# Half a weight chunk requested as three groups of rows instead of one transfer

**Profiler page.** One profiled execution on the slowest core, in us unless ns is written; L12 is line 12 of the kernel. 1 busy time (PEld: TensorE's weight loads), 2 busy tenths in 40 slices (PEclk: granted clock), 3 DMA queues, 4 the chain that ended last, 5 costly groups with the idle time before them and its releaser, 6 DMA issues.

```text
span 1079.2 us, 13387 instructions
## 1 busy us (share of the span) xinstructions
PE 1060.6 (98%) x5770; PEld 445.8 (41%) x5771; DVE 356.0 (33%) x574; ACT 151.4 (14%) x301; POOL 11.1 (1%) x27
## 2 busy tenths in 40 slices
PE   9999999999999999999999999999999999999996
PEld 7888663333333333333333333333333333333332
DVE  4376443333322233332222233323232232233223
ACT  2121143101111101111111111011111101101112
POOL 1000010000000000000000000000000000000001
PEclk9999999999999999999999999999999999999998
DMA  8875969999999999999999999999999999999995
GB/s 303 293 281 210 408 210 386 421 426 426 429 426 433 430 431 431 431 431 432 428 431 432 432 431 431 427 430 438 429 428 429 433 433 430 423 429 427 423 410 187
DMA packets 45836, 431.58 MB, mean 400 GB/s; under 512 B 5040, under 2 KB 20692, under 8 KB 26192
## 3 DMA queue, kind: packets, MB, share of 16 engines
q1 hardware_dynamic: 45120, 430.49, 95.4%
q10 hardware_dynamic: 656, 0.22, 0.1%
HBM read 427.10 MB, written 3.48 MB: 399 GB/s over the span
## 4 chain that ended last, share of the span: by engine, by line
PE 77%; DMA 21%; issue 0%; DVE 0%; ACT 0%; POOL 0%; POOLq 0%; DVEq 0%
PE bank L1061 35%; DMA ring_all<-in_w_up 18%; PE bank L1080 13%; PE bank L739 9%; PE bank L1133 5%; PE bank L1035 4%; DMA ring_all<-in_w_down 3%; PE bank L849 2%; PE bank L1072 2%; PE bank L1043 2%; PE bank L1053 1%; PE bank L1127 1%; PE bank L686 1%; PE bank L1140 1%; PE bank L857 1%; DMA ring_all<-in_w_in 1%
## 5 line engine op out<-in xcount | busy, mean ns | idle before, releaser
L1061 PE MATMUL bank<-ring_all,work 128*64 128x512 f32 x2040 | 483.5, 600 | 7.4 <-DMA ring_all<-in_w_up 7.3
L1061 PEld LDWEIGHTS bank<-ring_all,work 128*64 128x64 f32 x2040 | 134.2, 136 | 254.5 <-issue 242.3
L1080 PE MATMUL bank<-ring_all,work 128*64 128x512 f32 x992 | 225.8, 596 | 0.7 <-DMA ring_all<-in_w_down 0.6
L1940 DVE TENSOR_TENSOR h_tok<-h_tok,bank 128x1024 f32<-128x1024 f32 x62 | 75.7, 1221 | 220.5 <-PE bank L1133 220.5
L1080 PEld LDWEIGHTS bank<-ring_all,work 128*64 128x64 f32 x992 | 68.3, 137 | 129.5 <-issue 125.9
L739 PE MATMUL bank<-work,ring_all 128*128 128x264 f32 x384 | 87.0, 387 | 0.3 <-DMA ring_all<-in_w_in 0.3
L1910 DVE TENSOR_TENSOR work<-bank,bias_up 128x1024 f32<-128x1024 f32 x32 | 39.2, 1224 | 121.2 <-PE bank L1072 121.2
L739 PEld LDWEIGHTS bank<-work,ring_all 128*128 128x128 f32 x384 | 72.4, 190 | 12.7 <-DMA ring_all<-in_w_in 0.7
L1133 PE MATMUL bank<-work 64*128 64x512 f32 x248 | 70.0, 641 | 0.0
L1927 DVE TENSOR_TENSOR work<-work 128x512 f32<-128x512 f32 x32 | 22.2, 693 | 106.3 <-ACT work L1500 106.2
L1484 ACT ACTIVATE work<-bank 128x264 f32<-128x264 f32 x32 | 12.5, 390 | 312.0 <-PE bank L1053 312.0
(11 more groups left out here) (251 smaller groups left out, 546.6 us busy)
## 6 DMA issues: line engine op xcount, KB each, us to landing
ring_all<-in_w_up SPq DMA_DIRECT2D x40, 4096.0 KB, 33.2
ring_all<-in_w_down SPq DMA_DIRECT2D x20, 4096.0 KB, 34.2
ring_all<-in_w_up SPq DMA_DIRECT2D x33, 2048.0 KB, 14.5
ring_all<-in_w_down SPq DMA_DIRECT2D x15, 2048.0 KB, 16.7
ring_all<-in_w_up SPq DMA_DIRECT2D x29, 1024.0 KB, 9.8
ring_all<-in_w_down SPq DMA_DIRECT2D x18, 1024.0 KB, 11.4
ring_all<-in_w_in SPq DMA_DIRECT2D x13, 1024.0 KB, 5.9
ring_all<-in_w_out SPq DMA_DIRECT2D x4, 1024.0 KB, 11.7
```

Of the source, the lines that this page charges most:

```text
L1061: mm = pe.matmul(bank[half * CAP:(half + 1) * CAP, up_bank(n) + b, :].rearrange("q (k p) -> q p k", k=KT), x, src[half][:, b * 512:(b + 1) ...
L1080: mm = pe.matmul(bank[half * CAP:(half + 1) * CAP, Y, :], av[:, 2 * i + k, :], src[:, k * D + half * 512:k * D + (half + 1) * 512], start= ...
L1940: tt(rows, rows, bank[:, b:b + 2, :], ALU.add).then_inc(comb_added, 1)
```

**Timings so far.**

| what | before |
|---|---|
| time, median of 3 runs (lowest to highest) | 1081.42 us (1080.95 to 1081.8) |
| the profiled execution: its time | 1080.99 us |
| the profiled execution: its span | 1079.2 us |
| PE (TensorE matmul) busy | 1060.6 us, 98% |
| DMA queue of the loads, share of 16 engines | 95.4% |
| HBM read, mean rate | 427.10 MB, 399 GB/s over the span with the writes |
| idle of PE before up matmuls, on transfers | 7.3 us over the whole run |
| idle of PE before down matmuls, on transfers | 0.6 us over the whole run |

**Computes.**

```python
def expert_block(args):
    xb, e = args
    h = xb @ w_up[e] + b_up[e]
    h_glu = jnp.minimum(h[:, :D_FF], SWIGLU_LIMIT)
    h_lin = jnp.clip(h[:, D_FF:], -SWIGLU_LIMIT, SWIGLU_LIMIT)
    act = h_glu * jax.nn.sigmoid(SWIGLU_ALPHA * h_glu) * (h_lin + 1.0)
    return act @ w_down[e] + b_down[e]
```

**Patch.** The load of the first half of chunk 184 (the first 1 MB of the last expert's `w_up`) is issued as three transfers by rows: the 64 even rows; 51 odd rows (1, 3, ..., 101); 13 odd rows (103, 105, ..., 127). The two odd parts signal a new semaphore, for which TensorE waits beside the old one. The bytes, the buffer and the place in the order of loads are as before.

```diff
             def half_signal(s):
...
+            odd_rows_in = sem("odd_rows_in")
...
+            BY_ROWS = LAST - 8
...
+                    if s == BY_ROWS:
+                        half, rows_of = ring(s)[:, 0:2 * FF], chunk_src(stream[s])[:, 0:2 * FF]
+                        sp.dma_start(half[0:P:2], rows_of[0:P:2]).then_inc(half_in[s % RING], 16)
+                        sp.dma_start(half[1:102:2], rows_of[1:102:2]).then_inc(odd_rows_in, 16)
+                        sp.dma_start(half[103:P:2], rows_of[103:P:2]).then_inc(odd_rows_in, 16)
+                        fill(s, slice(2 * FF, 4 * FF), landed[s % RING])
+                        continue
                     if s in halved:
                         fill(s, slice(0, 2 * FF), half_in[s % RING])
                         fill(s, slice(2 * FF, 4 * FF), landed[s % RING])
...
                     if half == 0 and s in halved:
                         r, count = half_signal(s)
                         pe.wait_ge(half_in[r], count)
+                        if s == BY_ROWS:
+                            pe.wait_ge(odd_rows_in, 32)
```

**Forecast.** The prediction took the kernel near its end to be bound, only just, by its weight stream. Landings 0.9 us earlier would cut TensorE's idles as much, moving 1081.4 to 1080.5 us, range 1079.4 to 1082.2 us.

**After the run.** Run time stayed within half a per cent, up by 0.38%.

The kernel became slower: 1085.33 us (1083.97 to 1086.49) against 1081.42 us (1080.27 to 1081.9), the median of seven runs each; the ratio is 1.0038, 95% interval 1.0026 to 1.0049.

A forecast was written before the change was run, and what follows sets the result against it.

The forecast's parts named there:

- bound by the stream of weights: Near the end: waits hang on the first part of the last w_down until 1057 us, then TensorE works nearly unbroken.
- the gain to be had: Before 1057 us: about all that better transfers can give in this stretch, 1.9 us; waits before chunk 184 aren't touched.
- three idles of TensorE on transfers: Before 1057 us: TensorE idle for 0.56, 0.56 and 0.79 us; together they lose 0.9 us.
- moving rows between engines leaves each engine at 26.3 GB/s: Chunk 184's recut rows: 0.31 us per 8 KB row; thirteen engines 0.9 to 1.2 us earlier, three some 4.2 us later.
- a few engines, likely three, are ahead: Near the end: a few DMA engines lead by some microseconds and run dry; share falls to 0.85 at 1050 to 1052 us.
- all later landings come 0.9 us earlier: After the recut load: landings 0.9 us earlier if the three heavier engines are those ahead, by 4 us or more.
- Its way to a slower time: Landings up to 1057 us: heavier engines lack the lead, up to 3.3 us later than hoped, about 1083.8 us; slower by over 0.2%: 0.10.
- The gain that the prediction hoped for: At the kernel's end: TensorE's idles shrink and the end moves by 0.9 us, from 1081.4 to 1080.5 us.

**Why the prediction was wrong.**

**The main cause.** The first half of the chunk is 64 even and 64 odd rows. With the odd 64 asked for as 51 and 13, every DMA engine became slow: from 1020 to 1030 us all 16, fully busy, moved 260 instead of 417 GB/s, and a packet of 8 KB took 567 ns (median, 1021 to 1027 us) instead of 312 ns. The stream lost 4.9 us by the rates of 1010 to 1040 us, the last weights came later, and the median time rose by 3.9 us. With the odd 64 rows left as one transfer beside the even 64 the kernel took 1081.51 us, the time of before, so the cut into 51 and 13 rows is what cost.

Why such a cut is slow is shown on a split into two equal halves, where it is the writes into SBUF: partitions 0 to 63 and 64 to 127 took 1087.8 us; with the addresses read changed to every second row it was still 1088.41 us; with the partitions written changed to even and odd, and the addresses read kept, 1081.57 us. For the cut into 51 and 13 rows the same cause is argued, not shown: it had the same signs, and reading the 51 rows from addresses 8 KB instead of 64 KB apart left the time at 1084.69 us and the rate of 1020 to 1030 us at 265 GB/s. No run kept the stream fast with transfers of 51 and 13 rows, whichever partitions they wrote; with adjoining rows (64, 51 and 13) the kernel took 1089.68 us. So the uneven shares may have a part of their own in it.

**Which partitions a transfer writes.** The Trainium skill, page "SBUF — State Buffer", section "Door 1: The DMA port swizzle", states that the partitions are reached through 16 ports of 8 partitions each, and that partitions 0 to 63 reach only eight of them. The runs bear this out in direction: of the four splits into equal halves, the two with a slow stretch write partitions 0 to 63 in one transfer, and the two that write every second partition, which by that map reach all ports, keep 419 GB/s. By a port limit alone, an estimate from the page's eight ports and this trace's 421 GB/s, the two halves would have lost 2.5 us; they lost 7.2 us by the rates of 1010 to 1040 us, so the map fits which splits are slow, and not how much they lose. The Trainium skill, page "DMA: Bandwidth & Descriptors", section "The descriptor swizzle", states that in a transfer of 128 partitions each engine writes one port of its own. The same page of the Trainium skill, section "Why a DMA increments its semaphore by 16 and not by 1", states that a transfer uses the largest number of engines up to 16 that divides its rows, the lowest-numbered ones. By these, an estimate, 51 rows are 17 for each of three engines, and those engines leave their own ports for others'. No record of the trace names the engine of a packet, so the runs here don't show that step directly.

**Step by step.**

- The prediction took the kernel near its end to be bound by the stream of weights, only just. Right: in the profiled execution the start of the last down matmuls moved from 1057.08 to 1062.10 us, by 5.0 us. Some 1 us of that was there since the first 100 us of the execution, ahead of the change; the rest goes with the 4.9 us that the stream lost.
- It put the gain to be had at 1.9 us, three idles of TensorE on transfers (0.56, 0.56 and 0.79 us; the last is on a line of its own and comes on top of the 0.6 us that the table of the time before gives for down matmuls). They shrank to 0.16 us, but because TensorE itself had been held up before them.
- It held that moving rows between engines leaves each engine at 26.3 GB/s, 0.31 us for a row of 8 KB. This is the step that failed. The rate of an engine was taken to be its own, whatever the others do: at 260 GB/s over 16 busy engines it was 16.3 GB/s, 0.50 us for such a row, and from 1021 to 1027 us not one packet of 8 KB took less than 535 ns.
- It held that a few engines, likely three, are ahead by some microseconds. They were more: in the kernel before, eight of the 16 were on rows of the changed chunk or a later one at 1020 us, while the last row of the chunk before it began at 1023.01 us. Near the end the share falls to 0.71 from 1051 to 1052 us, the worth of 4.6 idle engines; after the change that dip is 0.84 (1056 to 1057 us).
- It held that all later landings come 0.9 us earlier. The landing that ends the wait for the last down matmuls came at 1062.0 instead of 1057.0 us.
- Its way to a slower time was three engines that finish late, 1083.8 us. That sum is too small by its own terms: three engines 4.2 us late, with no lead to use up, make 1081.4 + 4.2 = 1085.6 us. That this lies beside the measured 1085.33 us is luck, as the mechanism was another: TensorE's long wait, 4.48 us, was for a chunk asked for before the changed one (in the issues that began at 976.35 us, against 987.99 us), and a split with as many rows in each of two transfers (low and high) was slower still.
- It left out what a stall does to TensorE. After 4 us with next to no matmul the granted clock was 0.50, the lower of its two levels, and 16 matmuls took 5.35 us instead of 3.65 us, 1.7 us more. Most of the new delay stayed. When the ups went on, at 1035.70 us, TensorE was 8.1 us behind the kernel before (1027.59 us); at the last down matmuls it was 5.0 us behind, since the idles further on had nearly vanished. That end was set by the stream.

**What stays open.** The gain that the prediction hoped for, 0.9 us, may be there beneath the loss. Count the bytes landed and the start of the last down matmuls against the kernel before, each from where its execution stood at 1008 to 1014 us. Where 51 and 13 rows were used, that start moved less than the stream: 3.9 us for 4.8 us lost in the changed kernel, 3.6 for 4.6 with the 51 rows read from nearer addresses, 8.1 for 9.0 with adjoining rows, 0.9 to 1.0 us less each time. With two equal halves it did not: 7.3 for 7.1 us (low and high), 7.7 for 7.9 us (with every second row read), and within 0.3 us of each other where nothing was lost (even and odd rows). These are single executions, and no kernel had the uneven shares without the slow stretch, so it isn't shown. Of the 51 and the 13 rows, neither was run alone. Uneven shares on partitions that no other engine writes weren't tried.

**What to carry to other kernels.**

The rows of a transfer decide not only how much each DMA engine gets but which partitions the engines write at the same time; before a load is recut, compare the rate (GB/s) beside the busy share of the transfers in the stretch around it, since a share of 1.00 at 260 instead of 417 GB/s is packets that each take longer, not engines without work. If a load of 128 rows has to be cut in two by rows, cut it into even and odd rows (1081.51 us) and not into low and high ones (1087.8 us). When a stream is the bound, the first price to ask for is what a change does to the rate of everything that is in flight beside it, chunks asked for earlier too.

**What the runs showed that was not expected.**

- The way in which 1 MB of a stream of 431.58 MB is cut by rows slowed all 16 engines for about 10 us and cost 3.9 us in the changed kernel, and 6.6 us when it was cut into low and high halves. The 1.05 MB take only 2.5 us to move at 421 GB/s. Engines still on a chunk asked for before it were as slow: their packets of 16 KB took 1071 ns or more from 1021 to 1027 us, where the median before was 613 ns.
- A transfer can delay the landing of one that was asked for before it on the same queue: the chunk of 976.35 to 982.8 us landed at 1030.5 us, held up by the row transfers issued from 987.99 us on. With the odd rows left in one transfer TensorE had no wait there.
- The engines are far out of step: in the kernel before, the first began on the chunk of the change at 1015.43 us, and the last row of the chunk before it began at 1023.01 us, so rows of two chunks are written side by side for some 8 us.
- The addresses read mattered in none of the runs: 8 KB or 64 KB apart, 1084.69 us beside 1085.33 us; adjoining or every second row, 1088.41 us beside 1087.8 us and 1081.57 us beside 1081.51 us.
